# Causal mask in two-layer attention: products on GpSimd over the diagonal blocks instead of matmuls on TensorE

## Chip, cores and metric

One Trainium2 chip, 8 cores. The batch has 8 sequences and each core computes one of them with the same program; no core needs data of another. The metric is the device time in microseconds of the slowest core, as the median of the runs. In the profile PE is TensorE's matmuls and PEld its weight loads, DVE is VectorE, ACT is ScalarE, POOL is GpSimd and SP is SyncE.

## What is computed

Two layers of a decoder over 2048 tokens of width 1024, in each layer: a projection of the normalised input, three token mixers (pooling, differential attention, forgetting attention), their gated sum, a mixture of experts, and an embedding term. The change touches the two attentions only:

```
mask = key_position <= query_position
# differential attention, 4 heads, each with two maps of width 64
a = softmax(where(mask, q1 k1^T / 8, -inf)) - lam * softmax(where(mask, q2 k2^T / 8, -inf))
o = a @ v                                   # v has width 128
# forgetting attention, 8 heads of width 64, F a running sum of log-sigmoids
a = softmax(where(mask, q k^T / 8 + F_q - F_k, -inf))
o = a @ v
```

## The kernel before

The attention of a layer is cut into eight units: 0 to 3 are the differential heads (two maps each), 4 to 7 are pairs of forgetting heads. A unit is a list of steps. A step computes the scores of some keys against some queries, transposed (keys on the partitions), with two banks of PSUM for a pair of maps or heads; ScalarE takes exp of them into one of four tiles of probabilities (`PRO`, shown as `x_sb` in the profile, because it lies in that tensor); TensorE multiplies these with the values. The row sums come from a column of ones beside the values, so no maximum is subtracted.

A differential unit has 36 steps `(T, m)`: 256 queries against 256 keys, T from 0 to 7 and m from 0 to T. Its 8 steps with m = T (i = 0, 2, 5, 9, 14, 20, 27, 35 in the unit) lie on the diagonal. A forgetting unit has 40 steps `(q, kb)`: 512 queries against 128 keys; the last four of each q (i = 0 to 3, 8 to 11, 20 to 23, 36 to 39) lie on the diagonal. That is 32 + 64 diagonal steps in a layer, numbered through with the others as n = 0 to 303.

On the diagonal steps TensorE also adds the mask: a matmul of the identity with `negm` (0 or -30000) onto each 128 x 128 block of scores on the diagonal, four in a differential step (L838), two in a forgetting step (L848).

The order on each engine is written out by hand as a loop over n (`SPAN`); the engines meet at semaphores alone:

- TensorE, `attention_pe`: at n the scores of step n + 1 (`score_pe`), then the other jobs of n, then the values of step n - 1 (`value_pe`, L892 and L899). The jobs are parts of the next unit's projection (L697), the transposes of q and k that make the next unit's operands (K, L811), the transposes of outputs (Y, L984) and parts of the pooling mixer (L602, L611).
- ScalarE, `attention_act`: exp of step n first (L861 and L863 for differential steps, L868 and L870 for forgetting ones), then copies and small functions.
- VectorE, `attention_dve`: copies of projections out of PSUM (L711, L713, L715), the norm of q and k (L732, L749), the outputs of a finished tile (L931 to L957), and more.
- GpSimd, `attention_pool`, in this order at each n:

```
if i == 1: weights_convert      # two DMA issues, L680 and L681
memset at two places            # L1102
subnorm_pool of the tile that ended at n - 3        # L967, L969, waits for VectorE
decay_v_pool at i == 1, 6 and 14 of units 4 to 7    # 7, 11 and 15 products, L802
unit_load at i == 7             # three DMA issues, L674 to L676
gain_pool of the projection group that ended at n - 6   # L769 to L776, or L760 x4; waits for VectorE's L749
decay_v_pool of the next unit at i == 26            # 3 products
```

`decay_v_pool(u, 1)` waits until the last values of unit u - 1 are multiplied. After the loop GpSimd goes on with `branch_pool`, which issues the loads of the next stage's weights (L1137, L1138, L1152, L1153; TensorE uses them from L1172 on) into two slots.

Of the kernel before, what the change touches and what calls it, by code (L numbers as in the profile page):

```python
# [21 lines left out]
BIG = 30000.0  # L22
# [39 lines left out]
def emit(nc, NL, layer0, table):  # L62
# [38 lines left out]
    with es:  # L101
        es.enter_context(nc.allow_non_contiguous_dma(reason="tiny per-layer parameter vectors"))

        def sb(name, shape, dt):
            return es.enter_context(nc.sbuf_tensor(name, list(shape), dt))
# [53 lines left out]
        subg = sb("subg", [128, 128], F32)  # L159
        negm = sb("negm", [128, 128], BF16)  # L160
        wfz = sb("wfz", [128, 8, 8], BF16)
# [93 lines left out]
        def qsl(q):  # L255
# [21 lines left out]
        ones_pool, rope_pool, decay_dve, decay_act, vp_pool = (sig(n) for n in ("ones_pool", "rope_pool", "decay_dve", "decay_act", "vp_pool"))  # L277
        pwl_load = [sig("pwl_load%d" % i) for i in range(2)]
        s_mm, e_act, av_mm, o_rl, o_a, o_out, o_free, o_dd, o_ss, o_eps, o_rs, y_dve, y_tp, y_copy = (
            sig(n) for n in ("s_mm", "e_act", "av_mm", "o_rl", "o_a", "o_out", "o_free", "o_dd", "o_ss", "o_eps", "o_rs", "y_dve", "y_tp", "y_copy"))  # L280
# [538 lines left out]
        def score_pe(e, li, u, i):  # L819
# [8 lines left out]
            if u < 4:  # L828
                T, m = DSTEPS[i]
                for b in range(2):  # L830
                    c0 = 128 if m == T and b else 0
                    for a in range(2):
                        pa = slice(a * 64, (a + 1) * 64)
                        ins = e.matmul(pb[b0 + a][:, b * 256:b * 256 + 256 - c0], qk[pa, 1, tsl(2 * m + b)], qk[pa, 0, T * 256 + c0:(T + 1) * 256], start=(m < T or b == 0), stop=(m < T))  # L834
                if m == T:
                    for b in range(2):
                        for a in range(2):
                            ins = e.matmul(pb[b0 + a][:, b * 256:b * 256 + 128], ident_b[:], negm[:], start=False, stop=(b == 1))  # L838
            else:
                q, kb = FSTEPS[i]  # L840
                jd = kb - 4 * q
                c0 = max(0, jd) * 128
                for a in range(2):
                    pa = slice(a * 64, (a + 1) * 64)
                    ins = e.matmul(pb[b0 + a][:, c0:512], qk[pa, 1, tsl(kb)], qk[pa, 0, q * 512 + c0:(q + 1) * 512], start=True, stop=(jd < 0))  # L845
                if jd >= 0:
                    for a in range(2):
                        ins = e.matmul(pb[b0 + a][:, c0:c0 + 128], ident_b[:], negm[:], start=False, stop=True)  # L848
            ins.then_inc(*s_mm.up(li, u, i))

        def exp_act(e, li, u, i):
# [17 lines left out]
            else:  # L869
                e.activation(P.rearrange("p (a c) -> p a c", a=2)[:, :, c0:512], PSa[:, b0:b0 + 2, c0:512], AF.Exp, scale=0.125).then_inc(*e_act.up(li, u, i))  # L870

        def prev_tile(u, T):
            if T:
                return u, T - 1
            return (u - 1, 7 if u - 1 < 4 else 3) if u else None

        def value_pe(e, li, u, i):
            g = flat_no[(u, i)]
            P = PRO[g % 4]
            e.wait_ge(*e_act.at(li, u, i))  # L880
            T, m = (DSTEPS if u < 4 else FSTEPS)[i]
# [191 lines left out]
        def attention_pool(e, li):  # L1073
# [19 lines left out]
            for n in SPAN:  # L1093
                u, i = FLAT[n] if n >= 0 else (-1, -1)
                if i == 1:
                    if u < 7:
                        weights_convert(e, li, u)
# [622 lines left out]
        def const_of_pool(e):  # L1720
# [8 lines left out]
            e.tensor_copy(ident_b[:], ident_f[:])  # L1729
            e.tensor_scalar(negm[:], tri_f[:], -1.0, BIG, ALU.add, ALU.mult)  # L1730
            e.iota(tie_w, [[-1, 4]], base=4, channel_multiplier=0, allow_small_or_imprecise_dtypes=True)
# [177 lines left out]
```

## Time and profile before

| | us |
|---|---|
| median of 3 runs (lowest, highest) | 2732.72 (2727.2, 2734.33) |
| the profiled execution, its own time | 2734.04 |
| its span, slowest core (core 3) | 2732.5 |
| attention of the first layer, about | 95 to 640 |
| attention of the second layer, about | 1448 to 1988 |

The span runs from the first to the last instruction of the slowest core; the time of the same execution is 1.5 us longer. The eight cores' spans lie between 2703.3 and 2732.5 us. A row of a timeline gives start, duration, engine, line, and in brackets how long the engine was idle before it and what ended that; "x4" are four instructions in a row, merged. PE's durations overlap each other, since matmuls are pipelined; what a matmul costs is seen in the distance of the starts.

### The profile page before, as it was taken

What the parts mean: (1) busy time and instruction counts of PE and PEld (TensorE: products, weight loads), DVE (VectorE), ACT (ScalarE), POOL (GpSimd) and SP (SyncE); (2) the same over time, 40 slices, a digit from 0 to 9 for tenths busy, and PEclk for the clock granted to TensorE, in tenths of its full rate; (3) what the DMA queues carried; (4) which work ended last, traced back from release to release, by engine and by line L of the source; (5) the groups of instructions that cost most, each with busy time, mean ns of one, the idle gap of its engine ahead of it and who ended that gap; (6) DMA issues with size and microseconds to landing.
All of it is one profiled execution on the core that took longest, in us unless ns stands there. A gap on an engine that the chain in (4) does not pass through costs nothing.

```text
span 2732.5 us, 52358 instructions; the slowest of 8 cores (2703.3 to 2732.5 us)
## 1 busy us (share of the span) xinstructions
PE 2337.3 (86%) x17507; PEld 1268.4 (46%) x17507; DVE 1457.3 (53%) x2960; ACT 1211.2 (44%) x1755; POOL 972.5 (36%) x1447
## 2 busy tenths in 40 slices
PE   3788889888999949997777888898789999589978
PEld 3455555543444424454344555555444444244544
DVE  3666664554454653332876666555634547433348
ACT  5366666663212342212665666676622125222235
POOL 5344466550101123222544444565511112222231
PEclk9899999999999969998899999999999999699989
DMA  7655556625634235787643444344255342458854
GB/s 164 66 59 59 60 59 63 71 29 76 124 37 41 49 125 213 209 237 229 179 96 59 59 59 59 59 63 94 17 104 93 39 41 72 137 207 240 256 201 163
DMA packets 209217, 291.72 MB, mean 107 GB/s; under 512 B 154544, under 2 KB 163264, under 8 KB 200256
## 3 DMA queue, kind: packets, MB, share of 16 engines
q0 software_dynamic: 177888, 211.82, 42.9%
q1 hardware_dynamic: 31072, 76.56, 7.8%
q8 instruction: 151, 2.47, 0.4%
q14 instruction: 106, 0.87, 0.1%
HBM read 336.86 MB, written 97.62 MB: 159 GB/s over the span
## 4 chain that ended last, share of the span: by engine, by line
PE 64%; DVE 14%; issue 8%; DMA 6%; POOL 3%; ACT 2%; another core or an unknown queue 1%; DVEq 1%; ACTq 0%; POOLq 0%; SPq 0%
PE PSa L697 11%; PE PSa L1172 10%; PE PSa L1562 5%; PE PSa L1531 5%; PE PSa L1541 5%; PE PSa L1177 5%; PE PSa L892 3%; DMA wsl<-w_branch 3%; PE PSa L1646 2%; PE PSa L834 2%; PE PSa L845 2%; PE PSa L1188 2%; PE PSa L899 2%; DVE PR L647 2%; PE PSa L602 1%
## 5 line engine op out<-in xcount | busy, mean ns | idle before, releaser
L697 PE MATMUL PSa<-wsl,hT 128*128 128x384 bf16 x1792 | 374.3, 336 | 49.5 <-DVE x_sb L713 23.3
L1172 PE MATMUL PSa<-hT,wsl 128*128 128x512 bf16 x1536 | 369.9, 384 | 22.8 <-DMA wsl<-w_branch 20.8
L1204 ACT ACTIVATE TB<-PSa 128x512 bf16<-128x512 f32 x192 | 114.7, 597 | 458.2 <-PE PSa L1172 453.0
L868 ACT ACTIVATE x_sb<-PSa 128x1024 bf16<-128x1024 f32 x224 | 227.6, 1027 | 137.2 <-PE PSa L845 102.6
L861 ACT ACTIVATE x_sb<-PSa 128x1024 bf16<-128x1024 f32 x224 | 226.3, 1025 | 84.4 <-PE PSa L834 83.5
L1172 PEld LDWEIGHTS PSa<-hT,wsl 128*128 128x128 bf16 x1536 | 151.0, 99 | 210.1 <-issue 34.5
L711 DVE COPY TFa<-PSa 128x256 f32<-128x256 f32 x256 | 107.8, 421 | 261.8 <-PE PSa L697 261.6
L697 PEld LDWEIGHTS PSa<-wsl,hT 128*128 128x128 bf16 x1792 | 151.5, 99 | 176.8 <-issue 116.6
L802 POOL TENSOR_TENSOR R<-x_sb 128x260 bf16<-128x260 f32 x288 | 191.0, 697 | 55.0 <-PE PSa L899 54.5
L1177 PE MATMUL PSa<-yT,wsl 128*128 128x512 bf16 x768 | 197.9, 380 | 0.0
L1152 POOL DMA_DIRECT2D wsl<-w_in x48 | 42.5, 886 | 429.3 <-PE PSa L1177 410.8
L1589 DVE TENSOR_TENSOR TFa<-TFa,PSa 128x512 f32<-128x512 f32 (+2 forms) x112 | 62.0, 554 | 226.4 <-PE PSa L1541 174.8
L892 PE MATMUL PSa<-x_sb 128*128 128x129 bf16 x2176 | 178.7, 225 | 4.2 <-issue 3.8
L1225 DVE TENSOR_TENSOR TB<-TB,PSa 128x512 bf16<-128x512 bf16 x128 | 88.0, 687 | 165.1 <-PE PSa L1177 158.1
L892 PEld LDWEIGHTS PSa<-x_sb 128*128 128x128 bf16 x2176 | 147.1, 100 | 44.4 <-issue 22.6
L899 PE MATMUL PSa<-R,x_sb 128*128 128x65 bf16 x2176 | 126.4, 199 | 34.7 <-DVE x_sb L957 32.7
L1562 PE MATMUL PSa<-R,yT 128*128 128x512 bf16 x672 | 148.6, 381 | 7.3 <-DVE yT L1592 3.9
L760 POOL TENSOR_TENSOR x_sb<-TFa,qkg 128x256 bf16<-128x256 f32 x128 | 97.2, 788 | 150.5 <-DVE TFa L749 150.5
L899 PEld LDWEIGHTS PSa<-R,x_sb 128*128 128x128 bf16 x2176 | 111.1, 102 | 85.3 <-issue 55.7
L1574 ACT COPY TFa<-PSa 128x512 f32<-128x512 f32 (+2 forms) x56 | 26.9, 480 | 275.4 <-PE PSa L1537 214.1
L1531 PE MATMUL PSa<-yT,hT 128*128 128x512 bf16 (+2 forms) x768 | 135.2, 320 | 7.7 <-ACT TFa L1577 7.3
L1541 PE MATMUL PSa<-yT,hT 128*128 128x512 bf16 (+2 forms) x768 | 136.2, 321 | 3.2 <-DVE TFa L1589 2.5
(280 smaller groups left out, 4356.9 us busy)
## 6 DMA issues: line engine op xcount, KB each, us to landing
wgu_s<-moe_w_gu POOLq DMA_DIRECT2D x16, 2048.0 KB, 19.5
wsl<-w_in POOLq DMA_DIRECT2D x90, 256.0 KB
x_sb<-x SPq DMA_DIRECT2D x8, 2048.0 KB, 12.4
wdn_s<-moe_w_dn POOLq DMA_DIRECT2D x16, 1024.0 KB, 27.0
y_s<-PR SPq DMA_DIRECT2D x28, 512.0 KB
h_s<-yT SPq DMA_DIRECT2D x32, 256.0 KB, 2.5
x_s<-x_sb SPq DMA_DIRECT2D x4, 2048.0 KB, 6.8
x_sb<-x_s SPq DMA_DIRECT2D x4, 2048.0 KB, 10.3
```

Source lines behind the costliest of these rows:

```text
L697: ins = e.matmul(bk[:, 0:384], hT[:, k, tsl(t)], wv[:, k, 0:384], start=(k == 0), stop=(k == 7))
L802: ins = e.tensor_tensor(VP[T % 4][:, a:b], Vf[u % 2][:, a:b], decay[:, u - 4, a:b, :, T].unsqueeze(3).to_broadcast([128, b - a, 2, 65]), A ...
L861: e.activation(P, PSa[:, b0:b0 + 2, :].rearrange("p b c -> p (b c)"), AF.Exp, scale=0.125).then_inc(*e_act.up(li, u, i))
L868: e.activation(P, PSa[:, b0:b0 + 2, :].rearrange("p b c -> p (b c)"), AF.Exp, scale=0.125).then_inc(*e_act.up(li, u, i))
L892: ins = e.matmul(pb[4 + j][:, a * 129:(a + 1) * 129], P[:, at:at + 128], Vd[u % 2][:, kb, :], start=(kb == 0 and a == 0), stop=(kb == 2 * ...
L899: ins = e.matmul(pb[4 + a][:, j * 65:(j + 1) * 65], P[:, at:at + 128], VP[(2 * T + j // 2) % 4][:, m, a, :], start=(m == 0 and j == 0), st ...
L1172: ins = e.matmul(pb[bg], wv[:, k, :], hT[:, k, qsl(q)], start=(k == 0), stop=(k == 7))
L1177: ins = e.matmul(pb[bb], wv[:, 8 + k, :], yT[:, n * 4 + k, qsl(q)], start=(k == 0), stop=(k == 3))
L1204: e.activation(TB[g % 2][:, 0:512], pb[2 * (g % 2)], AF.Sigmoid).then_inc(*gate_act.up(li, g))
L1531: ins = e.matmul(pb[2 * fc][:, 0:rows], wv[:, k, fc * 128:(fc + 1) * 128], hTs[:, k, 0:rows], start=(k == 0), stop=(k == 7))
L1541: ins = e.matmul(pb[2 * fc + 1][:, 0:rows], wv[:, k, 256 + fc * 128:256 + (fc + 1) * 128], hTs[:, k, 0:rows], start=(k == 0), stop=(k == 7))
L1562: ins = e.matmul(pb[4 + ix % 3], ACT4[:, c, tt * 128:(tt + 1) * 128], WD[c // 2][:, c % 2, cg * 512:(cg + 1) * 512], start=(c == 0), stop= ...
```

## The change

The four or two mask matmuls are left out. The probabilities of a diagonal step are computed from unmasked scores, and then GpSimd multiplies the diagonal blocks in place with `keep`, a 128 x 128 triangle of ones: one instruction for each diagonal step, on 4 x 128 elements of each partition in a differential step and 2 x 128 in a forgetting one. TensorE's value matmuls of these steps wait for that product instead of for exp.

```diff
-        negm = sb("negm", [128, 128], BF16)
+        keep = sb("keep", [128, 128], BF16)
...
+        p_keep = sig("p_keep")
...
     (score_pe, units 0 to 3; the scores' matmuls now have start=True, stop=True)
-                if m == T:
-                    for b in range(2):
-                        for a in range(2):
-                            ins = e.matmul(pb[b0 + a][:, b * 256:b * 256 + 128], ident_b[:], negm[:], start=False, stop=(b == 1))
     (units 4 to 7)
-                if jd >= 0:
-                    for a in range(2):
-                        ins = e.matmul(pb[b0 + a][:, c0:c0 + 128], ident_b[:], negm[:], start=False, stop=True)
...
+        def on_diagonal(u, i):
+            T, m = (DSTEPS if u < 4 else FSTEPS)[i]
+            return m == T if u < 4 else m >= 4 * T
+
+        def keep_pool(e, li, u, i):
+            P = PRO[flat_no[(u, i)] % 4]
+            e.wait_ge(*e_act.at(li, u, i))
+            if u < 4:
+                blocks = P.rearrange("p (h c) -> p h c", h=4)[:, :, 0:128]
+                e.tensor_tensor(blocks, blocks, keep[:].unsqueeze(1).to_broadcast([128, 4, 128]), ALU.mult).then_inc(*p_keep.up(li, u, i))
+            else:
+                q, kb = FSTEPS[i]
+                c0 = (kb - 4 * q) * 128
+                blocks = P.rearrange("p (a c) -> p a c", a=2)[:, :, c0:c0 + 128]
+                e.tensor_tensor(blocks, blocks, keep[:].unsqueeze(1).to_broadcast([128, 2, 128]), ALU.mult).then_inc(*p_keep.up(li, u, i))
...
     (value_pe)
-            e.wait_ge(*e_act.at(li, u, i))
+            e.wait_ge(*(p_keep if on_diagonal(u, i) else e_act).at(li, u, i))
...
     (attention_pool, first thing at each n)
+                if n >= 0 and on_diagonal(u, i):
+                    keep_pool(e, li, u, i)
...
     (constants)
-            e.tensor_scalar(negm[:], tri_f[:], -1.0, BIG, ALU.add, ALU.mult)
+            e.tensor_copy(keep[:], tri_f[:])
```

## Rows read from the trace of the kernel before

**Rows 1.** The page: shares of the chain that ended last, by engine

```profile
PE 64%; DVE 14%; issue 8%; DMA 6%; POOL 3%; ACT 2%; another core or an unknown queue 1%; DVEq 1%; ACTq 0%; POOLq 0%; SPq 0%
```

**Rows 2.** Stretches: busy us (instructions) of each engine, granted clock, DMA

```profile
95.00:640.00 545.00, 471.64 (x4769) 286.26 (x4768) 330.33 (x852) 352.80 (x459) 277.00 (x427) 0.94 0.55 59
...
319.90:322.60 2.70, 2.64 (x16) 1.51 (x16) 2.40 (x8) 0.00 (x0) 2.70 (x4) 0.50 0.10 12
```

**Rows 3.** Groups by line and shape: count, busy us, mean ns

```profile
L772 POOL TENSOR_TENSOR x_sb<-TFa,qkg 128x192 bf16<-128x192 f32 x128 | 75.9, 621 | 0.0
...
L848 PE MATMUL PSa<-negm,ident_b 128*128 128x128 bf16 x256 | 37.6, 230 | 0.0
...
L838 PE MATMUL PSa<-negm,ident_b 128*128 128x128 bf16 x256 | 26.9, 231 | 0.0
...
L775 POOL TENSOR_TENSOR x_sb<-x_sb 128x128 bf16<-128x128 f32 x32 | 16.5, 514 | 0.0
```

**Rows 4.** Timeline, first layer, unit 0, the diagonal step i = 27

```profile
152.56 0.40 PE L838 MATMUL PSa<-negm,ident_b 128*128 128x128 bf16 x4
...
152.80 0.81 PE L697 MATMUL PSa<-wsl,hT 128*128 128x384 bf16 x4
...
153.11 0.81 ACT L863 ACTIVATE x_sb<-PSa 128x768 bf16<-128x768 f32 x1 [0.79 <-PE PSa L838]
...
156.09 0.51 PE L892 MATMUL PSa<-x_sb 128*128 128x129 bf16 x6
```

**Rows 5.** Timeline, unit 0, the diagonal step i = 20

```profile
143.75 1.59 POOL L769 TENSOR_TENSOR x_sb<-TFa,x_sb 128x256 f32<-128x256 f32 x2 [2.09 <-DVE TFa L749]
...
145.25 0.52 PE L892 MATMUL PSa<-x_sb 128*128 128x129 bf16 x6
...
147.89 0.47 POOL L776 TENSOR_TENSOR x_sb<-x_sb 128x128 bf16<-128x128 f32 x1
```

**Rows 6.** Timeline, unit 1, the diagonal step i = 14

```profile
200.00 0.71 POOL L969 TENSOR_TENSOR sm<-sm,mhalf 128x2 f32<-128x2 f32 x1
...
201.16 0.51 PE L892 MATMUL PSa<-x_sb 128*128 128x129 bf16 x6
```

**Rows 7.** Timeline, start of unit 3, the diagonal step i = 5

```profile
312.47 0.51 PE L892 MATMUL PSa<-x_sb 128*128 128x129 bf16 x6
...
316.83 1.01 PE L811 MATMUL PSa<-ident_b,x_sb 128*128 128x128 bf16 x8 [2.78 <-POOL x_sb L776]
...
317.64 0.84 POOL L969 TENSOR_TENSOR sm<-sm,mhalf 128x2 f32<-128x2 f32 x1 [0.43 <-POOL sm L967]
...
319.96 1.44 PE L697 MATMUL PSa<-wsl,hT 128*128 128x384 bf16 x4 [2.12 <-DVE x_sb L715]
```

**Rows 8.** Timeline, VectorE's products beside an idle and beside a busy POOL

```profile
308.61 0.61 DVE L937 SCALAR_TENSOR_TENSOR x_sb<-x_sb,sm 128x128 f32<-128x128 f32 x2 [0.17 <-DVE x_sb L931]
...
312.00 1.57 DVE L937 SCALAR_TENSOR_TENSOR x_sb<-x_sb,sm 128x128 f32<-128x128 f32 x2 [0.18 <-DVE x_sb L931]
```

**Rows 9.** Timeline, start of unit 5, the diagonal steps i = 1 and 2

```profile
438.13 6.02 POOL L802 TENSOR_TENSOR R<-x_sb 128x260 bf16<-128x260 f32 x7 [7.60 <-PE PSa L899]
...
442.04 0.29 PE L899 MATMUL PSa<-R,x_sb 128*128 128x65 bf16 x4
...
444.11 2.77 POOL L760 TENSOR_TENSOR x_sb<-TFa,qkg 128x256 bf16<-128x256 f32 x4
...
447.02 0.61 PE L811 MATMUL PSa<-ident_b,x_sb 128*128 128x128 bf16 x8 [0.80 <-POOL x_sb L760]
```

**Rows 10.** Timeline, end of the attention and the weights of the next stage

```profile
610.08 0.95 POOL L1137 DMA_DIRECT2D w_r<-w_route_group  x1
...
637.51 0.38 ACT L870 ACTIVATE x_sb<-PSa 128x256 bf16<-128x256 f32 x1 [0.39 <-PE PSa L848]
...
640.99 3.46 PE L1172 MATMUL PSa<-hT,wsl 128*128 128x512 bf16 x8 [0.89 <-DVE yT L989]
...
675.33 0.76 POOL L1153 DMA_DIRECT2D wsl<-w_branch  x1
...
679.49 3.16 PE L1172 MATMUL PSa<-hT,wsl 128*128 128x512 bf16 x8 [5.57 <-DMA wsl<-w_branch]
```

More of the change, by code:

```diff
@@ L833, in score_pe @@
                         pa = slice(a * 64, (a + 1) * 64)
-                        ins = e.matmul(pb[b0 + a][:, b * 256:b * 256 + 256 - c0], qk[pa, 1, tsl(2 * m + b)], qk[pa, 0, T * 256 + c0:(T + 1) * 256], start=(m < T or b == 0), stop=(m < T))
-                if m == T:
-                    for b in range(2):
-                        for a in range(2):
-                            ins = e.matmul(pb[b0 + a][:, b * 256:b * 256 + 128], ident_b[:], negm[:], start=False, stop=(b == 1))
+                        ins = e.matmul(pb[b0 + a][:, b * 256:b * 256 + 256 - c0], qk[pa, 1, tsl(2 * m + b)], qk[pa, 0, T * 256 + c0:(T + 1) * 256], start=True, stop=True)
             else:
@@ L844, in score_pe @@
                     pa = slice(a * 64, (a + 1) * 64)
-                    ins = e.matmul(pb[b0 + a][:, c0:512], qk[pa, 1, tsl(kb)], qk[pa, 0, q * 512 + c0:(q + 1) * 512], start=True, stop=(jd < 0))
-                if jd >= 0:
-                    for a in range(2):
-                        ins = e.matmul(pb[b0 + a][:, c0:c0 + 128], ident_b[:], negm[:], start=False, stop=True)
+                    ins = e.matmul(pb[b0 + a][:, c0:512], qk[pa, 1, tsl(kb)], qk[pa, 0, q * 512 + c0:(q + 1) * 512], start=True, stop=True)
             ins.then_inc(*s_mm.up(li, u, i))
```

## Prediction

> **What bounds the kernel.** I read the page first, for its chain of work that ended last: TensorE holds 64% of it and VectorE 14%, GpSimd 3% [rows 1]. So a matmul taken away can be worth its time, and GpSimd looks free. Then the stretches: in one layer's attention TensorE is busy for 471.6 of 545 us and GpSimd for 277 [rows 2]. The sum of GpSimd's work is thus no bound; what matters is where in its order the new products stand. For that I read the timeline of the diagonal steps, each of the 96 in a layer, and compare three times: the end of exp, the start of the value matmuls, and the end of what stands ahead of the product in GpSimd's order.
>
> Where GpSimd is free, TensorE is the one that is late: at step i = 27 of unit 0 exp ends at 153.11 + 0.81 = 153.92 and the values start at 156.09, 2.17 us later [rows 4]. That slack is the cover of the new product.
>
> **What is removed.** 512 mask matmuls [rows 3]. Their mean of 230 ns is pipelined; the price is the distance of the starts: four take 152.80 - 152.56 = 0.24 us [rows 4], 0.06 each. 512 x 0.06 = 30.7 us, less where TensorE then waits for something else. Bounds 15 and 31. ScalarE's exp starts up to 0.24 us earlier, at no gain since it is not waited for there. The constant costs one instruction as before.
>
> **What is added.** 192 products on GpSimd, of 512 elements a partition (64) or 256 (128). No row has two bf16 inputs; the nearest are 128 elements of f32 in 514 ns and 192 in 621 ns [rows 3], and four of 256 in 2.77 us, 0.69 each [rows 9]. From 128 to 256 that is 0.15 to 0.27 us per further 128; I take 0.7 us for 256 and 1.25 for 512, bounds 0.5 and 2.5 (half and double, should the two-byte type or the strides matter). With 0.13 us to hand over, a free GpSimd needs 1.4 or 0.85 us, under the 2.17: hidden. Some 65 to 70 of the 96 are of this kind and cost nothing; with that cover gone they would cost up to 1.4 each.
>
> **Where GpSimd isn't free.** It takes its instructions in order, and three things stand ahead of a product.
>
> First, `gain_pool`. Ahead of i = 20 in the differential units it waits for VectorE's L749, starts at 143.75 and ends at 148.36; the values of this step started at 145.25 [rows 5]. Now they start at 148.36 + 1.38 = 149.74: 4.5 us late. Four such places in a layer; in some GpSimd is a little less behind, so I take 4.1: 8 x 4.1 = 33 us. The next thing late is the tile's output on VectorE, which hangs on these values, so it moves along and gives little back.
>
> Second, `subnorm_pool`, which waits for VectorE. Ahead of i = 14 of unit 1 it ends at 200.71 and the values start at 201.16 [rows 6]: 200.71 + 1.38 - 201.16 = 0.9 late. Five places in a layer; unit 0 has the worse ones. At 0.9 to 2.0 (the slack wholly gone), 1.3 on average: 10 x 1.3 = 13 us.
>
> Third, the starts of units. In units 1 to 3 the product for i = 5 stands behind a gain and two subnorms, which end at 318.48, while the values started at 312.47 [rows 7]. They now start at 319.9. But TensorE stood still twice here, for 2.78 and 2.12 us, and began to work again at 319.96 [rows 7]. After 319.9 it has left to do what it did between 312.47 and 319.96, some 2.5 us, so the loss is 2.3, not 7.4. 6 x 2.3 = 14 us.
>
> In units 5 and 6 the product for i = 1 stands ahead of two DMA issues and the seven decay products, and those for i = 2 and 3 stand behind them and a gain. The decays began at 438.13 and the gain ended at 446.88; the values of i = 2 started at 442.04 [rows 9]. The product for i = 1 pushes the decays back by its own 0.7 us and by the two DMA issues, which now wait for it too; I take 1.5 us for both, so the gain ends about 448.3 and the values start at 449.2. TensorE had stood still for 0.80 there and 0.7 beside it [rows 9], and has 3.5 us of work left to the K transposes, which started at 447.02: now about 453, and with the decay's issues 6.9 us late. 4 x 6.9 = 28 us. In units 4 and 7 TensorE already waited about 4 us for VectorE at this place; I take 3 each: 12 us. The other late points of the forgetting units (a gain ahead of i = 22, the three DMA issues of `unit_load` ahead of i = 8 in unit 5) I take at 7 us a layer, bounds 0 and 15 by the forms above: 14 us.
>
> **What moves behind.** `branch_pool` now comes behind the products of the last steps. Its first issue stood at 610.08; the last exp ends at 637.89 [rows 10], its product at 638.7. Then L1137 and L1138 (1.84 us), L1152 and L1153 (1.66), and the landing, which for another block was 679.49 - 676.09 = 3.4 us behind the last issue [rows 10]: 645.6, against the 640.99 at which TensorE began. 2 x 4.5 = 9 us. SyncE's queue isn't touched.
>
> **Two corrections.** A new stall swallows stalls that stood close behind: TensorE stood idle for 545 - 471.6 = 73 us in a layer [rows 2], of which about 10 lie close behind late points and aren't counted yet: -19 us for both layers. Against that, after a stall of several us TensorE runs slow for a while: from 319.9 the granted clock was 0.50 (1.2 GHz) [rows 2], and four L697 took 1.44 us instead of 0.81 [rows 4, 7]. That is about 1.2 us each time, and there are some 7 new long stalls in a layer: +16 us.
>
> **Sum.** 33 + 13 + 14 + 28 + 12 + 14 + 9 = 123, less 31 for the masks, -19 and +16: +89 us. Against the profiled execution's own 2734.0 that is 2823; the median of the runs is 1.3 lower, so I say 2822, 3.3% slower.
>
> **Contention.** Two of VectorE's products took 0.61 us with GpSimd idle and 1.57 with GpSimd at work [rows 8], a loss of 0.96. VectorE's products of that kind stand right behind the diagonal steps, and so will meet the new ones; I count nothing for it, since most wait for the values and not beside them, and leave it to the upper end. The Trainium skill (SBUF — State Buffer, section Who interferes with whom) has a rule for it: a VectorE instruction with two inputs in SBUF and a GpSimd instruction that reads SBUF exclude each other; the trace agrees [rows 8]. By it, as an estimate, if every one of the 192 products held such an instruction up for its length, VectorE would lose 170 us, of which only what TensorE waits for counts. The Trainium skill (GPSIMD Engine Reference, section Engine selection) also says that products of whole tiles belong on VectorE, GpSimd being about twice as slow with two inputs; no row here has the same product on both.
>
> **Rivals.** (1) Faster: every product is done before TensorE comes to the values. For it: the 2.17 us of slack [rows 4] and 268 us of idle GpSimd in a layer [rows 2]. Then only the 31 us count: 2703. It is so if GpSimd is done with what stands ahead at least 1.4 us before the values' start; it is 3 to 6 us behind instead [rows 5, 7, 9], so it has 0.05. (2) The stalls are swallowed for the greater part: TensorE is late, but VectorE and ScalarE catch up, and the 73 idle us a layer [rows 2] shrink by half. That takes 45 more away: 2778. For it speaks that many of the idle times end with VectorE; against it that VectorE waits for these same values. 0.22. (3) The product is dearer, at the upper bound of its price: 1.25 us more at 26 late places in the differential units and 0.7 at 20 in the others, +46, and with contention 2870. 0.15. (4) The change does all it says, and by chance gain and loss cancel: 2733. 0.03.
>
> **Numbers.** Forecast 0.55, rivals 0.05, 0.22, 0.15 and 0.03. The range holds the forecast and the greater part of (2) and (3): 2768 to 2868. A measurement can tell about 0.3% (8 us) from no change; faster by more 0.05, within 0.03, slower 0.92.
>
> **What would show it.** L838 and L848 gone. 192 products at 1.25 and 0.7 us. TensorE's value rows L892 and L899 (now some lines up or down) with idle time ahead of them that ends with GpSimd, about 100 us in all, 4 to 5 us each at i = 20 and about 7 at i = 2 of units 5 and 6. TensorE waiting for the w_branch DMA at the start of both next stages. I am wrong in the size if these waits are there but VectorE's and ScalarE's have shrunk by as much, and wrong in kind if GpSimd is not behind at i = 20.

## The result, and the profile after

| | before | after |
|---|---|---|
| median (lowest, highest), us | 2733.52 (2727.20, 2930.66), 4 runs | 2878.98 (2876.89, 3118.38), 4 runs |
| ratio, 95% interval | | 1.0531 (1.0516 to 1.0546) |
| profiled execution, its span | 2734.04, 2732.5 (core 3) | 2877.80, 2876.2 (core 7) |

The change costs 145 us, 5.3%. The forecast was 2822, with a range to 2868: the direction is right, the size is short by 57 us. (In some executions the cores of one die run slower as a whole, whatever the kernel: the ratios and the times below leave these out, save the medians 2733.5, 2879.0, 2713.5 and 2768.9, which they raise by 0.3 to 1.2 us, and a kernel with fewer than three others has its times given one by one, with no interval.)

The page of after, slowest core (core 7): the chain that ended last, then the groups of the value matmuls.

```profile
PE 58%; DVE 12%; POOL 11%; issue 9%; DMA 6%; ACT 3%; another core or an unknown queue 1%; DVEq 0%; POOLq 0%; ACTq 0%; SPq 0%
...
L902 PE MATMUL PSa<-x_sb 128*128 128x129 bf16 x2176 | 186.4, 232 | 77.6 <-POOL x_sb L875 76.5
...
L909 PE MATMUL PSa<-R,x_sb 128*128 128x65 bf16 x2176 | 128.0, 200 | 97.8 <-POOL x_sb L880 85.7
```

GpSimd's share of the chain went from 3% [rows 1] to 11%. TensorE stands idle in front of the value matmuls (L892 and L899 before, L902 and L909 now), waiting for the two new lines, L875 (differential products) and L880 (forgetting products). Core 3, whose rows stand ahead of the prediction, says the same. Its groups of products, and its list of TensorE's waits (us in total, times, longest):

```profile
L880 POOL TENSOR_TENSOR x_sb<-x_sb,keep 128x256 bf16<-128x256 bf16 x128 | 86.6, 688 | 85.2 <-ACT x_sb L862 60.1 <-ACT x_sb L864 24.7
L875 POOL TENSOR_TENSOR x_sb<-x_sb,keep 128x512 bf16<-128x512 bf16 x64 | 74.3, 1162 | 48.6 <-ACT x_sb L857 48.6
```

```profile
PE PSa L909 <- POOL x_sb L880: 85.2, 26, 8.3
PE PSa L902 <- POOL x_sb L875: 84.8, 24, 7.1
...
PE PSa L1184 <- DMA wsl<-w_branch: 27.9, 10, 5.2
```

The products cost 1.16 and 0.69 us, as assumed (1.25 and 0.7). L838 and L848 [rows 3] are gone. TensorE waits for a product 50 times, 170 us in all; the other 142 products are done before their values are due. The prediction spoke of waits of about 100 us in all: the sum is larger, since at the starts of units it had priced the delay that is left over and not the whole wait, and since at i = 2 some 7 us (6.8 to 8.3) are waited in all four forgetting units, not in units 5 and 6 alone. Next the stretches of the two attention stages on core 3, before and after, from the first score to the first matmul of the next stage. Both lines called sum hold the two stages together.

```profile
95.00:641.00 546.00, 471.76 (x4770) 286.30 (x4770) 330.75 (x853) 352.80 (x459) 277.00 (x427) 0.94 0.56 59
1447.70:1989.50 541.80, 468.74 (x4770) 286.50 (x4770) 330.13 (x853) 352.35 (x459) 276.86 (x427) 0.94 0.39 61
sum 1087.80, PE 940.49 PEld 572.80 DVE 660.89 ACT 705.15 POOL 553.86; mean PE 470.25 PEld 286.40 DVE 330.44 ACT 352.58 POOL 276.93
```

```profile
94.10:704.50 610.40, 470.52 (x4514) 274.39 (x4514) 340.66 (x853) 352.48 (x459) 356.95 (x525) 0.90 0.47 52
1493.70:2107.30 613.60, 470.66 (x4514) 275.05 (x4514) 341.17 (x853) 352.47 (x459) 357.89 (x525) 0.90 0.36 52
sum 1224.00, PE 941.18 PEld 549.43 DVE 681.84 ACT 704.95 POOL 714.84; mean PE 470.59 PEld 274.72 DVE 340.92 ACT 352.47 POOL 357.42
```

These two stages grew by 136 us, nearly the whole loss; 10 us of this is the wait for the next stage's first weights, at the end of each. Three things are to be seen in the rows. TensorE has 512 matmuls fewer and is busy for as long as before (941 against 940 us): its granted clock fell from 0.94 to 0.90, and it does less work more slowly. GpSimd has 161 us more. And VectorE has the same 853 instructions in each stage, but they take 21 us longer (681.8 against 660.9), as the prediction told of [rows 8] under contention, where it counted nothing for it.

Three places of after, in the timeline of core 3. First layer, unit 2, the diagonal step i = 5: GpSimd, then TensorE.

```profile
258.48 0.99 POOL L977 TENSOR_SCALAR sm<-sm 128x2 f32<-128x2 f32 x1 [3.68 <-DVE x_sb L954]
259.61 0.72 POOL L979 TENSOR_TENSOR sm<-sm,mhalf 128x2 f32<-128x2 f32 x1
260.31 1.45 POOL L770 TENSOR_TENSOR x_sb<-TFa,x_sb 128x256 f32<-128x256 f32 x2
261.72 2.37 POOL L773 TENSOR_TENSOR x_sb<-TFa,qkg 128x192 bf16<-128x192 f32 x4
...
265.67 0.87 POOL L979 TENSOR_TENSOR sm<-sm,mhalf 128x2 f32<-128x2 f32 x1
266.51 1.21 POOL L875 TENSOR_TENSOR x_sb<-x_sb,keep 128x512 bf16<-128x512 bf16 x1
```

```profile
260.14 0.82 PE L698 MATMUL PSa<-wsl,hT 128*128 128x384 bf16 x4
267.86 0.81 PE L902 MATMUL PSa<-x_sb 128*128 128x129 bf16 x6 [6.89 <-POOL x_sb L875]
...
269.14 1.46 PE L698 MATMUL PSa<-wsl,hT 128*128 128x384 bf16 x4
```

GpSimd itself waits 3.68 us for VectorE, because its next instruction in order is a subnorm; then come that subnorm, a gain (L770 to L777), another subnorm, and only then the product. TensorE waits 6.89 us for a product of 1.21 us. Afterwards it is slow: four L698 take 1.46 us instead of 0.82. This is what answers to [rows 7]. Second layer, unit 1, i = 20, which answers to [rows 5], TensorE:

```profile
1625.85 0.81 PE L902 MATMUL PSa<-x_sb 128*128 128x129 bf16 x6 [4.28 <-POOL x_sb L875]
1626.59 0.61 PE L835 MATMUL PSa<-x_sb 64*128 64x256 bf16 x4
1627.13 2.74 PE L698 MATMUL PSa<-wsl,hT 128*128 128x384 bf16 x8
1629.67 1.03 PE L902 MATMUL PSa<-x_sb 128*128 128x129 bf16 x8
1630.63 0.39 PE L835 MATMUL PSa<-x_sb 64*128 64x256 bf16 x4
```

The wait is 4.28 us (forecast: 4.1 to 4.5), and 4.8 us go by until the score matmuls take their usual 0.39 again. Third, the start of the next stage in the first layer, which answers to [rows 10]: TensorE waits for the first branch weights, where before it waited only for VectorE.

```profile
704.47 1.01 PE L1184 MATMUL PSa<-hT,wsl 128*128 128x512 bf16 x2 [5.15 <-DMA wsl<-w_branch]
```

### The profile page after: what moved, and what is told of

Its sections match the earlier page's. It is cut to its first block, busy times and chain, and to the rows that moved or that the text cites. A ratio compares the mean times of both kernels' runs of the same rounds, so it can differ in the third digit from the quotient of the medians.

```text
span 2876.2 us, 51718 instructions; the slowest of 8 cores (2839.5 to 2876.2 us)
## 1 busy us (share of the span) xinstructions
PE 2357.2 (82%) x16995; PEld 1252.5 (44%) x16995; DVE 1478.7 (51%) x2960; ACT 1212.6 (42%) x1755; POOL 1130.5 (39%) x1639
## 4 chain that ended last, share of the span: by engine, by line
PE 58%; DVE 12%; POOL 11%; issue 9%; DMA 6%; ACT 3%; another core or an unknown queue 1%; DVEq 0%; POOLq 0%; ACTq 0%; SPq 0%
PE PSa L1184 10%; PE PSa L698 9%; PE PSa L1574 5%; PE PSa L1543 5%; PE PSa L1553 5%; PE PSa L1189 5%; DMA wsl<-w_branch 3%; PE PSa L902 3%; POOL R L803 2%; PE PSa L1658 2%; PE PSa L835 2%; PE PSa L842 2%; PE PSa L1200 2%; POOL x_sb L761 2%; PE PSa L909 2%
## 5 line engine op out<-in xcount | busy, mean ns | idle before, releaser
L698 PE MATMUL PSa<-wsl,hT 128*128 128x384 bf16 x1792 | 401.7, 355 | 43.4 <-DVE x_sb L714 20.0
L902 PE MATMUL PSa<-x_sb 128*128 128x129 bf16 x2176 | 186.4, 232 | 77.6 <-POOL x_sb L875 76.5
L698 PEld LDWEIGHTS PSa<-wsl,hT 128*128 128x128 bf16 x1792 | 152.0, 102 | 206.9 <-issue 143.5
L909 PE MATMUL PSa<-R,x_sb 128*128 128x65 bf16 x2176 | 128.0, 200 | 97.8 <-POOL x_sb L880 85.7
L902 PEld LDWEIGHTS PSa<-x_sb 128*128 128x128 bf16 x2176 | 151.5, 104 | 128.8 <-issue 108.8
L909 PEld LDWEIGHTS PSa<-R,x_sb 128*128 128x128 bf16 x2176 | 110.4, 102 | 156.0 <-issue 128.6
```

The source lines that it names most:

```text
L698: ins = e.matmul(bk[:, 0:384], hT[:, k, tsl(t)], wv[:, k, 0:384], start=(k == 0), stop=(k == 7))
L902: ins = e.matmul(pb[4 + j][:, a * 129:(a + 1) * 129], P[:, at:at + 128], Vd[u % 2][:, kb, :], start=(kb == 0 and a == 0), stop=(kb == 2 * ...
L909: ins = e.matmul(pb[4 + a][:, j * 65:(j + 1) * 65], P[:, at:at + 128], VP[(2 * T + j // 2) % 4][:, m, a, :], start=(m == 0 and j == 0), st ...
```

## The experiments

Line numbers shift by a few from kernel to kernel; the tiles and operations name the instruction. Unless another is named, rows are of core 3.

A whole execution is a blunt measure for single places: in the runs of before that stand beside experiment 1, core 3 alone spans from 2713.3 to 2732.5 us. The attention stages are steadier. Their length is read here as the distance of two starts of exp, which every kernel has 304 times in a layer: n = 0 to 144 for the differential units, 144 to 303 for the forgetting ones. As an example, the first layer with no mask at all and in after, n = 0, 144 and 303:

```profile
94.24 0.81 ACT L857 ACTIVATE x_sb<-PSa 128x768 bf16<-128x768 f32 x1 [9.03 <-PE PSa L835]
...
362.20 1.02 ACT L862 ACTIVATE x_sb<-PSa 128x1024 bf16<-128x1024 f32 x1 [0.72 <-PE PSa L842]
...
623.45 0.38 ACT L864 ACTIVATE x_sb<-PSa 128x256 bf16<-128x256 f32 x1
```

```profile
94.71 0.81 ACT L857 ACTIVATE x_sb<-PSa 128x768 bf16<-128x768 f32 x1 [9.04 <-PE PSa L835]
...
401.94 1.02 ACT L862 ACTIVATE x_sb<-PSa 128x1024 bf16<-128x1024 f32 x1 [0.72 <-PE PSa L842]
...
695.61 0.38 ACT L864 ACTIVATE x_sb<-PSa 128x256 bf16<-128x256 f32 x1 [0.18 <-PE PSa L842]
```

Here the differential units grew by 39.3 us and the forgetting ones by 32.4. "By positions" below is this measure, over both layers and as the mean of the eight cores of the profiled execution. In most kernels the single cores lie within 5 us of that mean, in those of experiment 4 within 8.

**1. No mask at all.**

```diff
-                if n >= 0 and on_diagonal(u, i):
-                    keep_pool(e, li, u, i)
...
-            e.wait_ge(*(p_keep if on_diagonal(u, i) else e_act).at(li, u, i))
+            e.wait_ge(*e_act.at(li, u, i))
```

> This kernel leaves out the causal mask altogether: no mask matmuls, no products, and the value matmuls wait for the exponential alone. The order theory (TensorE waits for products that stand behind late work in GpSimd's queue) takes the mask matmuls to be worth 512 x 0.06 = 31 us of a busy TensorE: 2702 us, between 2694 and 2712. The rival that TensorE is bound by other waits in the attention stages says that taking them out gives back under 12 us: 2722 to 2733. A third, that the masks also kept TensorE's clock from falling, gives over 2733.

Measured: 2713.5 us, ratio to before 0.9924 (0.9900 to 0.9948), 1.5 us over the first range. The mask matmuls are worth 20.6 us, neither the 31 nor the under 12. By positions it is 13 us in the differential units and 7 in the forgetting ones.

**2. Products that nobody reads.**

```diff
+        scr = xb(31360, 512)
...
-                blocks = P.rearrange("p (h c) -> p h c", h=4)[:, :, 0:128]
-                e.tensor_tensor(blocks, blocks, keep[:].unsqueeze(1).to_broadcast([128, 4, 128]), ALU.mult).then_inc(*p_keep.up(li, u, i))
+                blocks = scr.rearrange("p (h c) -> p h c", h=4)
+                e.tensor_tensor(blocks, keep[:].unsqueeze(1).to_broadcast([128, 4, 128]), keep[:].unsqueeze(1).to_broadcast([128, 4, 128]), ALU.mult).then_inc(*p_keep.up(li, u, i))
... (the same in the forgetting units; value_pe waits for exp)
```

> All 192 products stay in GpSimd's queue, at their places, behind the same waits for the exponential and with the same shapes, but they write an unused tile and the value matmuls wait for the exponential alone (so the causal mask is left out). The order theory: the loss is TensorE waiting, not GpSimd's 160 us of added work, so the time lies 0 to 25 us above the kernel with no mask at all: 2702 to 2728 us. The rival that the products' occupancy of GpSimd, or their contention with VectorE for memory, is the cost: at least half of the 145 us stays, 2775 us or more.

Each of these products also waits for the one before it, and reads `keep` twice and not the probabilities; they are a little shorter, 1.05 and 0.66 us, 139 us in the two stages against 161 in after.

Measured: 2768.9 us, ratio 1.0130 (1.0106 to 1.0155). That is 55 us over no mask at all, between the two expectations, and neither theory is right alone: 55 us come from the products' mere presence, and the other 110 (2879.0 - 2768.9) come when the values wait for them. The two attention stages of core 3, with no mask and with unread products:

```profile
sum 1059.40, PE 908.08 PEld 540.95 DVE 655.65 ACT 703.78 POOL 554.13; mean PE 454.04 PEld 270.48 DVE 327.83 ACT 351.89 POOL 277.07
```

```profile
sum 1101.70, PE 920.83 PEld 546.68 DVE 676.65 ACT 704.22 POOL 693.00; mean PE 460.42 PEld 273.34 DVE 338.32 ACT 352.11 POOL 346.50
```

Again VectorE's same instructions take 21 us longer (676.7 against 655.7) once GpSimd works beside them, and TensorE's the same matmuls 13 us longer, with a granted clock of 0.92 and 0.93 in the two stages instead of 0.94. Most of VectorE's 21 us lie in instructions with two inputs in SBUF, and its copies out of PSUM take what they took (first with no mask, then with unread products):

```profile
L712 DVE COPY TFa<-PSa 128x256 f32<-128x256 f32 x256 | 108.0, 422 | 246.3 <-PE PSa L698 246.1
...
L954 DVE SCALAR_TENSOR_TENSOR x_sb<-x_sb 128x128 f32<-128x128 f32 x128 | 38.6, 336 | 11.5 <-DVE x_sb L947 10.8
```

```profile
L713 DVE COPY TFa<-PSa 128x256 f32<-128x256 f32 x256 | 107.8, 421 | 246.6 <-PE PSa L699 246.1
...
L957 DVE SCALAR_TENSOR_TENSOR x_sb<-x_sb 128x128 f32<-128x128 f32 x128 | 46.0, 394 | 11.5 <-DVE x_sb L950 10.8
```

By positions the differential units are 16 us longer than with no mask and the forgetting ones 23. On core 3 18 us of 61 lie outside the stages. That is what one wait grew by, which was 13.7 us with no mask:

```profile
PE PSa L1188 <- DMA wsl<-w_branch: 31.9, 10, 8.2
```

**3. The same, with the first branch weights fetched earlier.**

```diff
+                if (u, i) == (7, 30):
+                    branch_first(e, li)      # the router's weights and the branch weights b = 0 and 1
... (branch_pool then begins at b = 2)
```

> The kernel whose products nobody reads, with one move: the router's weights and the first two sets of branch weights are fetched by GpSimd at step 30 of the last unit, ahead of that unit's last four products, instead of behind them. Of the 55 us that the unread products cost, core 3's positions put 24 and 20 in the two attention stages and about 15 between and behind them, where TensorE's wait for the branch weights grew from 12 to 27 us over the two layers. If that wait is a step of the loss, 8 to 15 us go: 2757 us, between 2752 and 2763. The rival, that the weights are late for another cause (the transfers themselves): 2765 to 2773.

> The kernel of unread products with its first branch weights fetched ahead of the last four, timed a second time, since its first four executions gave no interval (2753.6 and 2767.0 undisturbed). TensorE's wait for the branch weights had gone from 32 to 34 us down to 13 to 21 us. If these 15 us are on the path: 2755 us, between 2750 and 2762; if the wait only moves, 2765 or more.

Measured: 2753.6 and 2767.0 in two executions the first time; the second time 2759.4 as the median of three (2757.0 to 2764.1), ratio 1.0098 (1.0068 to 1.0128) against 1.0130 (1.0106 to 1.0155) for the kernel of experiment 2. The two intervals overlap, but all five executions lie below all three of that kernel (2767.6 to 2769.2). TensorE's wait for w_branch is 12.5 us in the first profile and 20.2 in the second, from 31.9, and the wait for the first of these weights, in the mean of the cores 14.6 us over both layers, is gone. In after the same wait is 10.7 us, and before there was none. So the late weights are a step of the loss, of some 9 us.

**4. Which of the unread products cost.** None at the starts of the forgetting units (`u < 4 or i >= 20`), and none in the forgetting units at all (`u < 4`).

```diff
-                if n >= 0 and on_diagonal(u, i):
+                if n >= 0 and on_diagonal(u, i) and (u < 4 or i >= 20):
```

> Unread products again, but none at steps 0 to 3 and 8 to 11 of the forgetting units (64 of the 128 forgetting products of the two layers are left, and all 64 differential ones); the causal mask is left out. By core 3's positions the unread products cost 13 and 11 us at the starts of the forgetting units, 6 and 7 in the differential units, some 5 in the rest, and 15 behind the attention stages. If it is GpSimd's backlog at the unit starts that holds up the next unit's transposes, these 24 us and no others go: 2745 us, between 2738 and 2752. The rival that the cost goes with GpSimd's added busy time wherever it lies (42 of 151 us less): 2769 - 15 = 2754 or more.

> Unread products in the differential units alone, none in the forgetting ones; the causal mask is left out. GpSimd's queue is then free at the end of the attention stage, as with no mask at all, so the branch weights come as early. By positions only 6 and 7 us are left of the 55: 2713.5 + 13 = 2727 us, between 2719 and 2734. The rival that the cost goes with GpSimd's added busy time (67 of 151 us are left): 2738 or more.

Measured: 2756.8 and 2765.9 for the first; 2736.7 for the second (median of five, 2727.5 to 2737.3), ratio 0.9991 (0.9961 to 1.0020). By the totals neither expectation holds: the first lies at or over the rival's 2754, and the second, 23 us over no mask, is 3 above one range and 1 below the other. By positions, against no mask at all, the forgetting units cost 23 us with all unread products, 9 with none at the starts, and 3 with none in these units at all. So the products at the starts cost 15 of the 23, and the later ones 6. The differential units cost 16, 17 and 17 in the three kernels, whatever the forgetting ones do. In the second kernel w_branch is waited for 12.7 us, as with no mask; in the first 29.8. Shown is, then: the unit starts count, and the weights count. By which way the differential units lose their 16 stays open.

**5. The masks back, beside the products.**

```diff
+                if on_diagonal(u, i):    # the four or two mask matmuls of before
+                    ... e.matmul(..., ident_b[:], negm[:], start=False, ...)
```

> The changed kernel with the mask matmuls put back beside the products (the mask is then applied twice, which alters nothing). The order theory: TensorE's waits end by GpSimd's clockwork, but outside the 50 stalls TensorE still sets the pace, so most of the 31 us comes back: 2895 to 2912 us. The rival that after the change GpSimd, not TensorE, sets the pace of the attention stages: within 10 us of the changed kernel's 2879.

Measured: 2892.8 us, ratio 1.0577 (1.0541 to 1.0612), 14 us over after: between the two expectations, 2 us under the first and 4 over the second. Of the 21 us that the mask matmuls are worth without products, two thirds come back; outside its waits TensorE still sets most of the pace, but not all of it.

**6. Products in the differential units only.**

```diff
-            e.wait_ge(*(p_keep if on_diagonal(u, i) else e_act).at(li, u, i))
+            e.wait_ge(*(p_keep if on_diagonal(u, i) and u < 4 else e_act).at(li, u, i))
... (mask matmuls in units 4 to 7, no products there)
```

> Products in the four differential units, mask matmuls in the four forgetting ones. By the positions of the scores in the two profiles the differential units of a layer lose 35 us each net of their masks; with the two layers: 2733 + 70 = 2803 us, between 2790 and 2818, so that about half of the loss is theirs and the other half (32 us of a forgetting half, and 5 us of branch weights that come late) is the forgetting units'. The order theory says too that no wait for a product is left behind the decay work. The rival, that the two halves' losses overlap (a delay early in a stage is given back later in it), gives less than 2775 us.

Measured: 2799.8 us as the median of three, ratio 1.0255 (1.0226 to 1.0284). Half and half, as expected, and TensorE's wait for the differential products is what it is with all of them (84.2 us, 24 times). The two halves add up: by positions the forgetting units behind them are within 1 us of before, so nothing is given back there.

**7. Another order on GpSimd.**

```diff
+        def ahead(u, i):
+            return {5: 2, 14: 2, 20: 1}.get(i, 0) if u < 4 else {2: 1, 3: 1, 8: 1}.get(i, 0)
+        def gain_later(n): ...   # differential i = 2: by 2; forgetting i = 1: by 1, 20: by 3, 21: by 2
...
-                if n >= 0 and on_diagonal(u, i):
-                    keep_pool(e, li, u, i)
+                for d in range(3):
+                    if 0 <= n + d < STEPS and ahead(*FLAT[n + d]) == d and on_diagonal(*FLAT[n + d]):
+                        keep_pool(e, li, *FLAT[n + d])
... (the forgetting units' weights_convert at i == 2 and no longer at i == 1)
```

> The changed kernel with all its products and all its results, and GpSimd's program in another order: the products of differential steps 5 and 14 two steps ahead, that of step 20 one step ahead (so before the gain product of step 19), those of forgetting steps 2, 3 and 8 one step ahead, and the gain products of steps 2 (differential), 1, 20 and 21 (forgetting) and the forgetting units' expert conversions issued after the masks' products. Measured so far: products that nobody reads cost 55 us over no mask (2713.5 to 2769), and reading them 110 more (2879). The order theory: the 110 are waits behind late work, and most of them go: 2800 us, between 2785 and 2830. The rival that the waits only move, to what is now behind the products (gains, decays): 2850 or more.

Measured: 2788.0 us in one execution; in its profile cores 4 to 7 span 2758.6 to 2771.7 us, against 2861.8 to 2876.2 in after. Some 90 to 104 us come back by order alone. Core 7 of this kernel, TensorE's waits:

```profile
PE PSa L812 <- POOL x_sb L777: 54.6, 16, 6.0
PE PSa L918 <- POOL x_sb L889: 46.9, 25, 4.7
```

The waits for the differential products are down from 76.5 us to 4.9, and those for the forgetting ones from 85.7 to 46.9. In return the K transposes (L812) wait 55 us for the gains that now stand behind the products; in after they waited 18 on this core. So the waits do move, but 37 us came where 110 went. With the earlier branch weights as well:

> The reordered kernel with that same move of the first branch weights. The reordered kernel ran at 2788.0 undisturbed. The move takes the same 8 to 15 us off if it works there: 2777 us, between 2771 and 2784. This is the best that products on GpSimd reach in this study; that it stays over the 2731 of before follows from the 55 us of the unread products less what the weights give back, and from the 27 us of waits for products left per attention stage. The rival that the order was the whole cause gives 2740 or less.

Measured: 2779.1 us, ratio 1.0190 (1.0163 to 1.0217): 9 us less, and the best that all 192 products on GpSimd reached.

**8. Work for TensorE in the waits.**

```diff
+            if fillers(u, i):     # 45 at i = 5 of units 1 to 3, 28 at i = 20 of units 0 to 3, 48 at i = 2 of units 4 to 7
+                e.wait_ge(*e_act.at(li, u, i))
+                for f in range(fillers(u, i)):
+                    e.matmul(pb[4][:, 264:512], ident_b[:], hT[:, 0, 0:248], start=False, stop=False)
             e.wait_ge(*(p_keep if on_diagonal(u, i) else e_act).at(li, u, i))
```

> The changed kernel, with TensorE given matmuls whose result nobody reads (128x128 by 248 columns, into columns of a value bank that are unused) just before the value matmuls that wait longest: 45 of them at step 5 of units 1 to 3, 28 at step 20 of every differential unit, 48 at step 2 of every forgetting unit, a little less than each wait is long. The waits stay. If the clock that falls in a wait and is low behind it is a cost of its own (the granted clock is 0.90 in the two attention stages after, 0.94 before), these 22 places give 1 to 1.5 us each back: 2850 us, between 2842 and 2865. The rival that the low clock only fills time in which TensorE would have waited elsewhere: 2872 to 2885.

Measured: 2852.3 us, ratio 1.0441 (1.0417 to 1.0465), 27 us under after, with more work on TensorE. Unit 2, i = 5, the place shown above:

```profile
256.68 4.93 PE L896 MATMUL PSa<-hT,ident_b 128*128 128x248 bf16 x45
263.75 0.50 PE L909 MATMUL PSa<-x_sb 128*128 128x129 bf16 x6 [2.15 <-POOL x_sb L875]
264.19 0.39 PE L835 MATMUL PSa<-x_sb 64*128 64x256 bf16 x4
264.51 0.82 PE L698 MATMUL PSa<-wsl,hT 128*128 128x384 bf16 x4
```

The values come when the product is done, as before, but the six L909 take 0.50 us instead of 0.81 and the four L698 0.82 instead of 1.46. The mean granted clock of the cores is 0.937 to 0.944, against 0.912 to 0.925 in after. The low clock behind these 22 waits costs 27 us. At i = 20 it is 2.1 us each (core 3, by positions), where the prediction had 1.2.

**9. Products only where GpSimd is free.**

```diff
+        def by_product(u, i):
+            return on_diagonal(u, i) and i in ((0, 2, 9, 27, 35) if u < 4 else (0, 1, 9, 10, 11, 20, 21, 36, 37, 38, 39))
... (mask matmuls at the other diagonal steps)
```

> Products only at the steps where GpSimd's queue is free (differential steps 0, 2, 9, 27, 35; forgetting steps 0, 1, 9 to 11, 20, 21, 36 to 39), mask matmuls at the others (5, 14, 20; 2, 3, 8, 22, 23). 336 of the 512 mask matmuls are gone: two thirds of their measured 20.6 us, 13 us gained. GpSimd keeps 106 of its 151 us of products: if their occupancy costs in proportion, 0.7 x 55 = 38 us lost. The theory of the two costs (waits behind late work, and work pushed back by the products' occupancy): 2745 us, between 2728 and 2762. The rival that only the waits at the late steps cost anything: 2721, so faster than before. A third, that waits appear at the steps left: over 2770.

Measured: 2761.4 us as the median of three (2759.7 to 2767.6), ratio 1.0126 (1.0097 to 1.0155): at the top of the expected range. TensorE's waits for products are 9.3 us in all, so hardly any of the 31 us over before is waiting for a product; the wait for w_branch is 28.9.

```profile
PE PSa L1196 <- DMA wsl<-w_branch: 28.9, 10, 8.7
...
PE PSa L921 <- POOL x_sb L892: 9.3, 11, 1.7
```

By positions the forgetting units are 24 us longer than before and the differential ones 9 shorter: against no mask at all the latter lose 4, and mask matmuls are back at three of their eight diagonal steps. So the products at i = 0, 2, 9, 27 and 35 of the differential units cost hardly anything, and those of the forgetting units cost though TensorE doesn't wait for them.

**10. Products on VectorE.**

```diff
 (attention_dve, behind the job copies of step n; gone from attention_pool)
+                if n >= 0 and on_diagonal(*FLAT[n]):
+                    keep_pool(e, li, *FLAT[n])
```

> The same 192 products, on VectorE instead of GpSimd, each placed after the projection copies of its step. The order theory: the 55 us of GpSimd's pushed-back work and the 110 us of waits behind late gains and decays both go, and what is left is VectorE's own added work (it is busy 61% of the attention stages) and one engine more between the exponential and the value matmuls: 2735 us, between 2715 and 2770, so near the kernel before. The rival that any hop between the exponential and the value matmuls is the cost, whichever engine makes it: over 2800.

Measured: 2743.5 us, ratio 1.0045 (1.0028 to 1.0061). The same 192 instructions:

```profile
L880 DVE TENSOR_TENSOR x_sb<-x_sb,keep 128x256 bf16<-128x256 bf16 x128 | 42.7, 342 | 14.6 <-ACT x_sb L864 8.5 <-ACT x_sb L862 6.0
L875 DVE TENSOR_TENSOR x_sb<-x_sb,keep 128x512 bf16<-128x512 bf16 x64 | 31.3, 497 | 0.0
```

The hop between exp and the values is the same; 135 of the 145 us are gone with the queue it goes through and with the products' shorter time, which this run doesn't part. TensorE's waits for them:

```profile
PE PSa L902 <- DVE x_sb L875: 38.8, 21, 4.5
...
PE PSa L909 <- DVE x_sb L880: 22.5, 17, 3.0
```

**11. Products on VectorE only where it is free**, with mask matmuls elsewhere; and the same with mask matmuls in all of the forgetting units.

```diff
+            return on_diagonal(u, i) and ((u, i) not in ((0, 14), (1, 5), (2, 5), (3, 5), (3, 20)) if u < 4 else i not in (2, 3, 22))
+            return on_diagonal(u, i) and (u < 4 and (u, i) not in ((0, 14), (1, 5), (2, 5), (3, 5), (3, 20)))
```

> Products on VectorE, but only at the steps where its queue was free in the profile of the kernel with all products there; mask matmuls at the others (step 14 of unit 0, step 5 of units 1 to 3, step 20 of unit 3, steps 2, 3 and 22 of the forgetting units). All products on VectorE gave 2743.5, with 29 us of waits for them in core 3's first attention stage, nearly all at the steps now left to the matmuls. 88 of the 512 mask matmuls come back: 3.5 of their 20.6 us. The order theory: some 60% of the 58 us of waits of both layers come off the time (the share that the waits on GpSimd's products had: 110 of 170), so 2743.5 - 35 + 3.5 = 2712 us, between 2703 and 2724: faster than before by 0.3% to 1%. The rival that VectorE's added work is itself what costs the 30 us over no mask at all: 2732 us or more.

> As the kernel before it in this list in the differential units; mask matmuls throughout the forgetting ones. 256 + 40 of the 512 mask matmuls are there. No wait for a product is expected. The worth of the masks left out is 216/512 x 20.6 = 8.7 us: 2731 - 9 = 2722 us, between 2715 and 2730, if VectorE's added work in these units costs nothing. The rival that VectorE's added work costs as much as it saves: 2730 or more.

Measured: 2731.1 us, ratio 0.9999 (0.9982 to 1.0015) for the first, a miss: the waits for products fell from 61 us to 8, and only 12 us came of it. The second: 2726.2 us, ratio 0.9986 (0.9973 to 0.9999), the best version here that keeps the mask. It is barely faster than before, and by less than 0.3%.

## Why the size was wrong, step by step

By positions, over no mask at all (the forecast's 16 us for the slow clock are put to the seven long stalls of a layer, four at i = 20 and three at the starts of differential units):

| term | forecast | products unread | after |
|---|---|---|---|
| differential units | 33 + 13 + 14 + 16 = 76 | 16 | 81 |
| forgetting units | 28 + 12 + 14 = 54 | 23 | 66 |
| stalls swallowed | -19 | | in the rows above |
| outside the stages, the branch weights above all | 9 | 14 | 14 |
| sum over no mask | 120 | 53 | 161 |
| mask matmuls | -31 | | -20 |
| sum over before | 89 | | 141 |

These are means of the eight cores; the slowest one's median moved by 145.

**Right.** The prices of the products, and how many are hidden (142 of 192; the forecast said 65 to 70 of 96). The order of GpSimd's queue as the cause of the waits: experiment 7 moves products and gets 90 to 104 us back, experiment 10 changes the engine and gets 135. The wait at i = 20. The differential units, 81 us against 76. The first branch weights, 10.7 us late against 9.

**The step that failed** is the one that costs the products that nobody waits for at nothing ("Some 65 to 70 of the 96 are of this kind and cost nothing"), and with it "I count nothing for it" under contention. In the differential units the step holds (experiment 9). In the forgetting units it fails: 24 us over before in experiment 9, with 9 us of waits. With all 192 products there and none waited for, the two stages lose 39 us and the whole program 55 (experiment 2); of such pushing back the forecast had counted only 1.5 us at each start of units 5 and 6, 6 in all. Such a product costs in two ways that were both in sight. It pushes back what stands behind it in GpSimd's order; at the starts of the forgetting units the decays and gains have little slack (experiment 4: 15 us), and at the end the weights come late. And while it runs, VectorE's instructions with two inputs take longer: 21 us over the two stages (experiment 2, and the stretches of after). The prediction's own row for this [rows 8] showed a loss of 0.96 us for two instructions; it was put off to the upper end. The Trainium skill (SBUF — State Buffer, Who interferes with whom) says that GpSimd and a two-input VectorE instruction lock each other out of a port that they share. The traces agree on which instructions grow (336 to 394 ns with two inputs in SBUF, 422 and 421 for the copies), and the 21 us stay far below the prediction's upper estimate of 170 us. What part of the loss each of the two ways has isn't settled: no run holds up VectorE without holding up GpSimd's queue.

**What agrees by luck.** After loses 110 us more than the kernel of unread products, and the forecast for the waits was 114 - 19 + 16 = 111. But the two aren't the same quantity: the forecast's was meant over no products at all, and there the stages lose 147. Nor do the parts agree: the slow clock is worth 27 us (experiment 8) and not 16, and for units 5 and 6 the sum uses 6.9 us a start where its rows give 5.7 (449.2 + 3.5 - 447.02). And whether the correction of -19 is real stays open. If waits and pushing back simply add up, the stages should lose 111 and the 33 that weren't counted, 144, which is near 147. But read place by place, the terms without the -19 give 130, also too little, and then no stall was swallowed beyond what they held. The runs don't decide between the two.

**The mask matmuls** were taken at the upper bound of 31, and gave 20.6: a term mis-sized by 10, inside the bounds that the prediction gave (15 and 31).

**Rivals.** The swallowed stalls (2778), the faster outcome (2703) and the chance balance (2733) are out. The first of these took 45 us off for half of 73 idle us in each layer, which would be 73. The dearer product (2870) came nearest in time, but mostly for the wrong reason: the products cost what was assumed; the contention that it also named is there. Experiment 1 gives what the faster rival would have had at best, 2713.

## What to carry to other kernels

Before moving work to an engine that looks half idle, read its program order: an instruction is as late as what stands ahead of it, and what stands behind it becomes late in turn, even if nobody waits for the new one. Cost the second effect as well, by the slack of each instruction behind the new one, not only the first. And ask what the removed instructions were worth: here 21 us at the very most were to be gained, so of 161 us added on another engine hardly any could be allowed to show. When two runs are compared, measure single stages between two events that both have, for a whole execution moves by more than the effect that is looked for.

## What the runs showed of the hardware

- The same product took 0.50 us on VectorE and 1.16 on GpSimd for 512 bf16 elements of a partition, 0.34 and 0.69 for 256: a factor of 2.3 and 2.0. The Trainium skill (GPSIMD Engine Reference, 4.1 Engine selection) puts GpSimd at about twice as slow with two inputs; the runs agree.
- 139 us of added products on GpSimd, with a result that no other instruction reads, lengthened VectorE's 1698 unchanged instructions by 21 us (experiment 2). A product of two inputs in SBUF went from 336 to 394 ns in the mean, a copy out of PSUM stayed at 422 and 421.
- Matmuls without any use, put into TensorE's waits, made a kernel 27 us faster: the four L698 behind such a wait took 0.82 us instead of 1.46, and the granted clock of the cores rose from 0.912 to 0.925 up to 0.937 to 0.944.
